# The decode branches of a token mixer taken apart and interleaved, with RWKV's five vector spreads on GpSimd

## The diff under test

The loop over branches is replaced by an order written out for PE, ACT and DVE. The parts of branch b + 1 stand between those of branch b, RWKV's sums stand between both, and `dve_rw_keys` is put one part at a time behind other steps. For this, the scores of branch 1 get bank 6, `kdT` moves from the buffer `big` (where `oacc` lies) to `mix`, the prompt's transposes use banks 0 and 1 in turn in place of 0 to 3, and the squares and the normalisation of the prompt's output are split off. The five spreads go to GpSimd (`pool_rw_spread`), into two buffers in turn; the new semaphore `z_used` tells PE that DVE has read a sum, so that banks 4 and 5 are free.

```diff
-        kdT = big[:, 0:2048]
+        kdT = mix[:, T_RW * TOK:T_RW * TOK + 2048]
...
-        def act_prompt_root(act, T, link):
+        def act_prompt_squares(act, T, link):
...
+        def dve_prompt_norm(dve, T, link):
...
+                dve.tensor_scalar(merged[:, t, 0:SEQ], ps[:, t % 2, :], vec[:, V_GRP + t:V_GRP + t + 1], None, ALU.mult)\
...
+                if t >= 2:
+                    pe.wait_ge(S("om_ready"), at("om_ready", t - 1))
...
+        SCORES = (2, 6, 2)
...
+            else:
+                pe.wait_ge(S("wwin_in"), at("wwin_in", 64))
+                pe.wait_ge(S("om_ready"), at("om_ready", 4))
...
+            pe_decode_scores(pe, T, 0)
+            pe_rw_decode(pe, T, 0)
+            pe_decode_keys(pe, T, 1)
+            pe_decode_turn(pe, T, 0)
+            pe_rw_decode(pe, T, 1)
+            pe_decode_scores(pe, T, 1)
+            pe_decode_values(pe, T, 0)
+            pe_prompt_out(pe, T)
+            pe_rw_decode(pe, T, 2)
+            pe_decode_turn(pe, T, 1)
+            pe_decode_keys(pe, T, 2)
+            pe_rw_decode(pe, T, 3)
+            pe_decode_scores(pe, T, 2)
+            pe_decode_values(pe, T, 1)
+            pe_decode_turn(pe, T, 2)
+            pe_rw_decode(pe, T, 4)
+            pe_decode_values(pe, T, 2)
...
+            act_prompt_squares(act, T, link)
+            act_decode_exp(act, T, link, 0)
+            act_decode_keys(act, T, 1)
+            act_prompt_root(act, T, link)
+            act_decode_exp(act, T, link, 1)
+            act_decode_keys(act, T, 2)
+            act_decode_exp(act, T, link, 2)
...
-            dve_rw_spread(dve, T, link, 0)
...
+            dve_decode_max(dve, T, link, 0)
+            dve_rw_keys(dve, T, link, 8)
+            dve_decode_weigh(dve, T, link, 0)
+            dve_rw_decode(dve, T, link, 0)
+            dve_decode_turned(dve, T, link, 0)
+            dve_rw_keys(dve, T, link, 9)
+            dve_prompt_norm(dve, T, link)
+            dve_rw_decode(dve, T, link, 1)
+            dve_decode_max(dve, T, link, 1)
+            dve_rw_keys(dve, T, link, 10)
+            dve_decode_weigh(dve, T, link, 1)
+            dve_prompt_out(dve, T, link)
+            dve_rw_decode(dve, T, link, 2)
+            dve_decode_turned(dve, T, link, 1)
+            dve_rw_keys(dve, T, link, 11)
+            dve_rw_decode(dve, T, link, 3)
+            dve_decode_max(dve, T, link, 2)
+            dve_rw_keys(dve, T, link, 12)
+            dve_decode_weigh(dve, T, link, 2)
+            dve_decode_turned(dve, T, link, 2)
+            dve_rw_decode(dve, T, link, 4)
+            dve_rw_keys(dve, T, link, 13)
...
-        zz = big[:, 2048:3072].rearrange("p (x k) -> p x k", k=HD)
+        zz = [v.rearrange("p (x k) -> p x k", k=HD)
+              for v in (big[:, 2048:3072], mix[:, T_RW * TOK + 2048:T_RW * TOK + 3072])]
...
+            if n:
+                pe.wait_ge(S("z_used"), at("z_used", n))
+            else:
+                pe.wait_ge(*stage("oacc_ready"))
+            z = zz[n % 2]
...
-        def dve_rw_spread(dve, T, link, n):
-            v = (nkk, wdec, bb, xm[:, 2:4, :], xm[:, 0:2, :])[n][:, :, SEQ:TOK]
-            for m in range(2):
-                ins = dve.tensor_tensor(zz[:, m * DEC:(m + 1) * DEC, :],
-                                        v[:, m].unsqueeze(2).broadcast_to((P, DEC, HD)),
-                                        i2.unsqueeze(1).broadcast_to((P, DEC, HD)), ALU.mult)
-            link(ins)
-            dve.sem_inc(S("z_ready"), 1)
+        def pool_rw_spread(pool, T, link):
+            pool.wait_ge(*stage("oacc_ready"))
+            pool.wait_ge(*stage("w_ready"))
+            for n, x in enumerate((nkk, wdec, bb, xm[:, 2:4, :], xm[:, 0:2, :])):
+                v = x[:, :, SEQ:TOK]
+                if n >= 2:
+                    pool.wait_ge(S("zb_ready"), at("zb_ready", n - 1))
+                for m in range(2):
+                    ins = pool.tensor_tensor(zz[n % 2][:, m * DEC:(m + 1) * DEC, :],
+                                             v[:, m].unsqueeze(2).broadcast_to((P, DEC, HD)),
+                                             i2.unsqueeze(1).broadcast_to((P, DEC, HD)), ALU.mult)
+                link(ins)
+                pool.sem_inc(S("z_ready"), 1)
...
-                dve_rw_spread(dve, T, link, n + 1)
+                dve.sem_inc(S("z_used"), 1)
...
+            pool_rw_spread(pool, T, link)
```

More of the change, by code:

```diff
@@ L140 @@
     "wu_out wu_out_d wwin_in x_cos x_dec_out x_in x_ready x_rows_out x_t xc_a xc_d xc_p xc_t xh_ready xl_ready "
-    "y_masked y_mm y_out y_st y_t z_ready zb_ready "
+    "y_masked y_mm y_out y_st y_t z_ready z_used zb_ready "
 ).split()
@@ new lines, in pe_decode_scores @@
+        def pe_decode_scores(pe, T, br):
+            n, sb = br - 1, SCORES[br]
+            if br:
+                pe.wait_ge(S("kd_out"), at("kd_out", 4 * (n + 1)))
+                for b in range(DEC):
+                    pe.matmul(ps[0:64, sb, 0:PAST], qz[1][:, b, :], kdT[:, b * PAST:(b + 1) * PAST],
+                              start=b == 0, stop=b == DEC - 1, skip_group_check=True)
+                for b in range(DEC):
+                    ins = pe.matmul(ps[0:64, sb, PAST:PAST + DEC], qz[1][:, b, :], kT[n][:, SEQ:TOK],
+                                    start=False, stop=b == DEC - 1, skip_group_check=True)
+            else:
+                for b in range(DEC):
+                    off = SEQ // CS + b * (PAST // CS)
+                    ins = pe.matmul(ps[0:64, sb, 0:NCMP_D], qz[0][:, b, :], kcmp[:, off:off + NCMP_D],
+                                    start=b == 0, stop=b == DEC - 1)
+            ins.then_inc(S("ds_ready"), 1)
@@ new lines, in pe_decode_values @@
+        def pe_decode_values(pe, T, br):
+            n = br - 1
+            pe.wait_ge(S("dpt_out"), at("dpt_out", br + 1))
+            if br == 1:
+                pe.wait_ge(S("svpage_in"), at("svpage_in", DEC * NPAGE * 16))
+            for b in range(DEC):
+                c = slice(b * NQ, (b + 1) * NQ)
+                for m in range(2 if br else 1):
+                    v, w = ((vdn, wvd)[n][:, 2 * b + m, :], P) if br else (vcd[0:NCMP_D, b, :], NCMP_D)
+                    ins = pe.matmul(ps[:, 7, c], v, dPT[0:w, m, c], start=br == 0 and b == 0,
+                                    stop=False, skip_group_check=True)
+            if br:
+                off = 384 if br == 1 else 640
+                ins = pe.matmul(ps[:, 7, 0:64], rows[0:DEC, QT, off:off + P], dPT[0:DEC, 2, :],
+                                start=False, stop=br == 2, skip_group_check=True)
+            ins.then_inc(S("do_ready"), 1)
@@ new lines, in dve_decode_weigh @@
+        def dve_decode_weigh(dve, T, link, br):
+            nk = PAST + DEC if br else NCMP_D
+            if br == 0:
+                dve.wait_ge(S("gD_in"), at("gD_in", 16))
+            dve.wait_ge(S("de_ready"), at("de_ready", br + 1))
+            link(dve.reciprocal(dst_[:, 3:4], dst_[:, 2:3]))
+            link(dve.tensor_tensor(dst_[:, 3:4], dst_[:, 3:4], gD[:, br:br + 1], ALU.mult))
+            link(dve.tensor_scalar(dP[:, 0:nk], dP[:, 0:nk], dst_[:, 3:4], None, ALU.mult))
+            dve.sem_inc(S("dp_ready"), 1)
```

162 lines of the change are left out of this document (56 added, 106 removed).

## What the kernel has to compute

```python
s = masked_softmax(q @ k_branch); o += gate[branch] * (s @ v_branch)   # compressed, selected, window
def wkv7_step(S, inp):
    r, w, k, v, kk, a = inp
    sk = einsum('bhvk,bhk->bhv', S, -kk)
    S = S * w[:, :, None, :] + sk[..., None] * (kk * a)[:, :, None, :] + v[..., None] * k[:, :, None, :]
    return S, einsum('bhvk,bhk->bhv', S, r)
```

## Where the time went without the edit

| | before |
|---|---|
| median of 3 runs | 2770.88 us (2770.14 to 2774.92) |
| the profiled execution's own time | 2767.02 us |
| its span | 2765.2 us |
| PE busy | 2561.2 us, 93% |
| DVE / ACT / POOL busy | 1419.6 / 848.8 / 36.8 us |

### Profiler output for the unedited kernel

The page is one execution under the profiler, slowest core; times in us unless marked ns, Lnnn a source line. Parts: engine busy times, 40 slices in busy tenths (PEclk is TensorE's granted clock), DMA queues, the critical chain, the costliest instruction groups (busy, mean ns, idle before and its releaser), DMA issues.

```text
span 2765.2 us, 52659 instructions
## 1 busy us (share of the span) xinstructions
PE 2561.2 (93%) x22567; PEld 2430.7 (88%) x22567; DVE 1419.6 (51%) x2077; ACT 848.8 (31%) x1516; POOL 36.8 (1%) x36
## 2 busy tenths in 40 slices
PE   7999999988968989999989999999788788999998
PEld 6999998977748879999989999899666588899997
DVE  3444326956756574442264442377477466544423
ACT  4222224134411342222242222332343113322222
POOL 0000000010000000000000000001100000000000
PEclk9999999998978999999999999999878799999998
DMA  3333234330020213333323333342302002233332
GB/s 105 91 91 91 87 92 113 92 92 16 10 52 14 67 55 92 91 92 90 93 69 91 91 89 92 94 115 57 104 1 54 8 19 78 69 91 91 89 90 73
DMA packets 406367, 206.86 MB, mean 75 GB/s; under 512 B 51604, under 2 KB 403646, under 8 KB 406128
## 3 DMA queue, kind: packets, MB, share of 16 engines
q1 hardware_dynamic: 406208, 204.55, 26.0%
HBM read 197.86 MB, written 11.30 MB: 76 GB/s over the span
## 4 chain that ended last, share of the span: by engine, by line
PE 82%; DVE 12%; ACT 4%; issue 2%; DMA 1%; SPq 0%; DVEq 0%; ACTq 0%
PE ps L555 20%; PE ps L558 20%; PE ps L556 20%; PE ps L1427 2%; PE ps L329 2%; PE ps L292 2%; PE ps L1303 1%; PE ps L1405 1%; PE ps L330 1%; PE ps L331 1%; PE ps L1388 1%; PE ps L365 1%; DVE rstd L464 1%; PE ps L1627 1%; PE ps L1877 1%
## 5 line engine op out<-in xcount | busy, mean ns | idle before, releaser
L555 PE MATMUL ps<-xnH,wH 128*128 128x260 f32 x3232 | 845.5, 283 | 8.3 <-DVE wL L543 4.9
L556 PE MATMUL ps<-xnL,wH 128*128 128x260 f32 x3232 | 840.7, 282 | 0.0
L558 PE MATMUL ps<-xnH,wL 128*128 128x260 f32 x3232 | 650.2, 283 | 0.0
L555 PEld LDWEIGHTS ps<-xnH,wH 128*128 128x128 f32 x3232 | 609.3, 189 | 11.7 <-ACT rstd L409 5.9
L556 PEld LDWEIGHTS ps<-xnL,wH 128*128 128x128 f32 x3232 | 607.3, 188 | 0.2
L543 DVE TENSOR_TENSOR wL<-nat,wH 128x1024 fp32r<-128x1024 f32 (+1 forms) x336 | 390.1, 1182 | 400.5 <-ACT wH L539 399.3
L558 PEld LDWEIGHTS ps<-xnH,wL 128*128 128x128 f32 x3232 | 497.5, 188 | 0.0
L539 ACT ACTIVATE wH<-nat 128x1024 fp32r<-128x1024 f32 (+1 forms) x336 | 343.2, 1024 | 415.9 <-DMA nat<-in_ffn_down 183.3
L556 PE MATMUL ps<-actL,wH 128*128 128x260 f32 x1296 | 338.7, 283 | 0.0
L555 PE MATMUL ps<-actH,wH 128*128 128x260 f32 x1296 | 338.7, 283 | 0.0
L558 PE MATMUL ps<-actH,wL 128*128 128x260 f32 x1296 | 261.0, 282 | 0.0
(11 more groups left out here) (369 smaller groups left out, 3499.4 us busy)
## 6 DMA issues: line engine op xcount, KB each, us to landing
nat<-in_ffn_gate SPq DMA_DIRECT2D x88, 512.0 KB, 3.7
nat<-in_ffn_up SPq DMA_DIRECT2D x88, 512.0 KB, 3.7
nat<-in_ffn_down SPq DMA_DIRECT2D x64, 512.0 KB, 3.7
nat<-in_w_in SPq DMA_DIRECT2D x36, 512.0 KB, 3.7
nat<-in_ffn_down SPq DMA_DIRECT2D x32, 384.0 KB, 3.2
nat<-in_w_out SPq DMA_DIRECT2D x48, 128.0 KB, 2.7
big<-in_cmp_w SPq DMA_DIRECT2D x8, 512.0 KB, 8.4
nat<-in_w_in SPq DMA_DIRECT2D x16, 256.0 KB, 3.3
```

Source lines behind the costliest of these rows:

```text
L555: pe.matmul(out, wH[:, slot(u), k, :], x[:, t], start=first and k == 0, stop=False)
L556: pe.matmul(out, wH[:, slot(u), k, :], xl[:, k0 + k, t], start=False, stop=False)
L558: ins = pe.matmul(ps[:, bank + h, 0:HALF], wL[:, slot(u), k, :], x[:, half(h)], start=False, stop=last and k == nk - 1)
```

## A guess before measuring

PE and DVE taking turns in the decode stages, 152.3 us, was all the change worked on. A walk to 53.9 us a stage saved 21.1 and 23.4, 44.5 in all, off median 2770.9: 2726, range 2710 to 2744.

## Timing with the edit

The edit saved 1.6% of the run time.

The changed kernel takes 2729.6 us (median of 4 runs, 2722.7 to 2731.2) beside 2772.8 us for the kernel before (4 runs on the same chip, 2770.1 to 2774.9). The ratio is 0.984, with a 95% interval of 0.9819 to 0.986: faster, by 43 us, though by less than 2%. The forecast was 2726.

A forecast was written before the change was run, and what follows sets the result against it.

The forecast's parts named there:

- Step 1: Start of the decode stage: first spread on GpSimd takes 2.7 us, first sum at 1.2 GHz ends at 6.3.
- Steps 2 to 4: Keys of branch 1 through prompt's transposes: sum 1 ends 11.3 us, branch 0's values 17.7, transposes 21.5 after 2 us held.
- Step 5: Sum 2 ends at 25.1 us, keys of branch 2 at 28.1, sum 3 at 29.9; window load at 23 does not bind.
- Step 6: Scores of branch 2 end at 34.4 us, values of branch 1 at 38.7, its turn without waiting at 39.2.
- Step 7: Stage end: sum 4 takes 2.7 us, branch 2's values 6.9, the tail 5.1, ending at 53.9.
- bound (b): GpSimd beside DVE's scans and normalisation: 0 to 3.7 us a layer, 7.4 in all; the forecast counted nothing.
- The rule on engines: Guide's advice to keep elementwise work on VectorE, GpSimd being about half as fast; all spreads on path add 13 us.
- spreads on the path: Rival in the decode stages: each sum waits 1.3 us longer for its spread, 13 us in all, 2739; no separate chance.
- The clock did not stay low: Rival on PE's clock in the decode stages: half or more stays low, 23 us saved, 2748; chance 0.13.
- The slower case: Rival: a GpSimd spread takes far longer than its row and sum 4 waits; 2808 at 16 us each; chance 0.04.
- The signs: Decode stage: wrong if sums wait for `z_ready`, clock falls to 0.5 through scores, or branch 2's keys wait for window load.
- the forecast case: The decode stages run as walked, with each bound as part of the range, 2708 to 2742; chance 0.78.

The follow-up runs named there:

- experiment 6: Changed kernel with sum 2 on PE moved between the second and third group of the prompt's transposes: 2726.8 us, ratio 0.9841.
- experiment 10: Kernel with sum 2 between the second and third prompt group, plus a separate semaphore for each half of the window load: 2726.6 us, ratio 0.9838.
- experiment 1: Changed kernel with the new order kept but the five spreads back on DVE: 2735.6 us, ratio 0.9877.
- experiment 4: Changed kernel with each spread written twice on GpSimd: 2742.6 us, ratio 0.9895.
- experiment 8: Changed kernel with DVE's scans one slot later and four idle 512-column products on PE ahead of the first sum: 2729.2 us, ratio 0.9851.
- experiment 7: Changed kernel with DVE's scans one slot later, so that none runs beside the first two spreads: 2723.6 us, ratio 0.984.
- experiment 2: Kernel before the change, old order kept, with only the spreads moved to GpSimd with two buffers: 2777.9 us, ratio 1.003.
- experiment 12: Changed kernel with sum 2 early, split window wait, later scans, four idle products before sum 0, plus two idle products before branch 2's turn: 2726.8 us, 0.984.

## Afterwards

### Why the prediction held, step by step

The mechanism was right: PE and DVE took turns, and the order covered PE's waits. The forecast saved 21.1 and 23.4 us in the stages, 22.8 and 24.7 were measured. That the totals agree so well is in part luck. Branch 2's values ran at 2.4 GHz, 3.1 us a stage less than the 6.83 that other executions show; with those the saving in the two stages would have been about 41 us. And outside the stages, where the forecast had no change, the profiled execution lost 3.2 us. In us from the release, layer 0:

| step | forecast | measured |
|---|---|---|
| 1: sum 0, keys of branch 1 | 2.7, 6.3 | 2.3, 5.9 |
| 2: sum 1 | 9.5 | 8.8 |
| 3: values of branch 0 | 15.8 | 15.2 |
| 4: wait ahead of the third group | 2 | 2.19 |
| 5: sum 2, keys of branch 2 | 21.5, 25.6 | 22.1, 26.1 |
| 5: sum 3 | 28.1 | 29.1 |
| 6: values of branch 1 | 34.4 | 35.5 |
| 7: sum 4, values of branch 2 | 39.2, 41.9 | 39.8, 43.2 |
| end | 53.9 | 52.4 |

- **Step 1.** The product on GpSimd took 1.04 us, not 1.29. The 1.29 is that of another product: with DVE idle it takes 1.31 us (564.35, shown in the last part), so it was not DVE that made it longer. It has 520 elements and two full operands, where the spread has 512 and repeats both by broadcast; which of these counts, no run shows.
- **Steps 2 to 4.** The causes were right, and the turns wait for nothing, as said. Two sizes were not: sum 1 waited 0.32 us for `z_used`, which was costed at nothing, and in step 4 the third and fourth groups ran at 1.2 GHz (1.97 us, where the first two took 1.09), so that sum 2 came 0.6 us late though the values of branch 0 had come 0.6 early.
- **Step 5.** Keys of branch 2 ran 0.5 us longer up to sum 3, which waited 0.39 for `z_used`, again at nothing in the forecast: the product ahead of that signal on DVE (L1978) took 0.61 us longer beside spread 4. The load ended within 781 to 782 (DMA share 0.76, then 0), over 3 us ahead of the keys; experiments 6 and 10 show it as the next bound.
- **Step 6.** The scores took the 4.5 us that I had put down, the values and the turn 0.4 less.
- **Step 7.** Mis-sized twice. Sum 4 took 3.4 us up to the next row, at 1.2 GHz, for 2.7; the values of branch 2 took 3.7, at 2.4 GHz, for 6.9; the tail took 0.4 more than the 5.1. The net is 2.2 us to the good; sum 4 came 0.6 late, and the stage ended 1.5 early. I had copied the clock of that place from before, where PE came to it from a pause. Experiments 1, 4, 6, 8 and 10 show in layer 0 the 6.83 us that I forecast.
- **Contention, bound (b).** The range of 0 to 3.7 us a layer was short: 2.8 for the scans where I had 1.6, 1.35 for the normalisation where I had 2.1, and 0.6 for L1978, which I had not seen, 4.8 together. "I take nothing" held for the scans: experiment 7 takes them from beside spreads 0 and 1 and changes nothing. It did not quite hold for the other two. L1978's excess is the 0.39 us of step 5. And DVE came to branch 1's maximum 0.67 us behind the end of its scores, where before it followed by 0.11 us, so by my estimate 0.56 us of the normalisation's excess went into PE's wait ahead of the third group. That is about 1 us of layer 0's path; no run takes it away. Nor do the two engines simply take turns here: GpSimd's spreads stay at 2.04 us (one of 2.23), and DVE pays.
- **The rule on engines.** The Trainium skill's GPSIMD Engine Reference (4.1, Engine selection) has GpSimd at about half VectorE's rate with two inputs. The trace has 1.04 beside 0.65 us for the spread's product, 1.6 times, and 1.31 beside 0.70 for a product of 520 elements with full operands, 1.9 times. The rule's case, spreads on the path, holds for the first spread alone (PE waits 3.35 us for it), and experiment 2 is where the move costs, by another way than the rate.
- **The rivals.** The clock did not stay low as a whole, though it did through the last step of other executions. The slower case, a spread far longer than its row, did not come; experiment 2 shows the real price of GpSimd, DVE's scans, which the same change pays in an order that puts them ahead of what PE waits for.
- **The signs.** Of those that were to show the prediction wrong, none came: the first sum does wait for `z_ready`, but for the first spread, as step 1 has it, and the other four don't. The stated ranges do not quite agree with each other: the forecast case has 2708 to 2742, the last part 2710 to 2744. Both hold the 2729.6.

What stays open: why the clock comes back at the end of sum 4 in some executions and not in others. In experiment 12, with two more wide products ahead, it came back in both layers; a rule that would forecast it for another order I can't give. Nor can I say what lowers the clock ahead of the first release and between the stages.

### What to carry to other kernels

Where two engines take turns at half load each, an order that puts independent work into each wait is worth more than moving work to a third engine: here 39 us beside 8, of which some 5 are the clock. Ask of work moved to GpSimd not what it takes there but what DVE does beside it, and whether someone waits for that; the same move cost 0.3% in one order and brought some 0.4% in the other, there with intervals that overlap. And before covering the next wait, look at what ends behind it (here a load, for which PE then waited 1.85 us) and at the clock of the narrow matmuls that follow, which took back 3 us in layer 0 of experiments 6, 8 and 10.
